# Normalized token tiles turned by a product with the diagonal of their scales

### What is the reference?

```python
def rms_norm(x, g):
    y = x * lax.rsqrt(jnp.mean(x * x, axis=-1, keepdims=True) + RMS_EPS)
    return y * g

# layer 1
h = rms_norm(x, norm_mix_pre);  proj = h @ w_in            # stage 0
...                                                        # attention mixers
x = x + rms_norm(mixed @ w_out, norm_mix_post)
h = rms_norm(x, norm_ffn_pre)                              # stage 1
x = x + rms_norm((silu(h @ w_gate) * (h @ w_up)) @ w_down, norm_ffn_post)
# layer 2
h = rms_norm(x, g_attn_2);  p = h @ w_in_2                 # stage 2
...                                                        # convolutions, attention
x = x + y @ w_out_2
h2 = rms_norm(x, g_ffn_2)                                  # stage 3
x = x + square(relu(h2 @ w_ff1)) @ w_ff2
```

### What does the change do?

A tile is no longer scaled. VectorE writes a 128x128 diagonal of the tile's scales (the identity times the scale of each partition), and the turn is a product of each block of raw rows with that diagonal, which scales and turns at once. The diagonal lies in `acc` or, in stage 0, in `gs`. In stage 0 the squares of a tile are one pass over 1024 columns, so that VectorE adds nothing there and ScalarE waits for its own squares; the first tile's load is issued ahead of that of the identity.

```diff
@@ Kernel
+    def diag(self, stage, i):
+        return self.acc[:, i, 0:P] if stage else self.gs[:, 0, P * i:P * i + P]
@@ SyncProgram.setup
+        self.load("x0_load0", k.x0[:, 0, :], self.x_rows()[:, 0, :])
         self.load("got_ident", k.con[:, 0:first], k.consts[:, 0:first])
-        self.load("x0_load0", k.x0[:, 0, :], self.x_rows()[:, 0, :])
@@ TensorProgram.turn
-        rows = [k.x0, k.acc, k.acc, k.acc][stage][:, i, :]
+        rows = (k.x1 if stage else k.x0)[:, i, :]
...
-            self.wait_ge("scaled_dve", q + 1)
-            self.wait_ge("scaled_act", q + 1)
+            self.wait_ge("diag_made", q + 1)
             for j in range(4):
-                m = self.nc.tensor.transpose(bank[:, P * j:P * j + P], rows[:, P * (4 * half + j):P * (4 * half + j + 1)],
-                                             k.C("ident"))
+                m = self.nc.tensor.matmul(bank[:, P * j:P * j + P], rows[:, P * (4 * half + j):P * (4 * half + j + 1)],
+                                          k.diag(stage, i), start=True, stop=True)
@@ ScalarProgram.x0_squares
-        for n in range(2):
-            self.square(1, i, n, self.k.x0[:, i, HALVES[n]])
+        k = self.k
+        self.wait_ge("squares", self.squares)
+        self.squares += 2
+        scratch = k.gs[:, 1:3, :].rearrange("p n s -> p (n s)")
+        self.act(scratch, k.x0[:, i, :], ACT.Square, accum_out=k.stat[:, 1, 2, i:i + 1]).then_inc(k.sem["squares"], 2)
@@ ScalarProgram.rstd
-        self.wait_ge("sumsq", index + 1)
+        if index < TT:
+            self.wait_ge("squares", 2 * index + 2)
+        else:
+            self.wait_ge("sumsq", index - TT + 1)
@@ ScalarProgram.scale
-        self.rstd(1, i, index)
-        self.wait_ge("rstd", index + 1)
-        self.act(to[:, i, HALVES[1]], rows[:, i, HALVES[1]], ACT.Copy,
-                 scale=k.stat[:, 1, 4, i:i + 1]).then_inc(k.sem["scaled_act"], 1)
+        self.rstd(1, i, rstd_index(stage, i))
@@ VectorProgram.scale
-        self.rstd(1, i, index)
+        if stage:
+            self.rstd(1, i, index)
+        else:
+            self.wait_ge("got_ident", 16)
         self.wait_ge("rstd", index + 1)
-        self.nc.vector.tensor_scalar(to[:, i, HALVES[0]], rows[:, i, HALVES[0]], k.stat[:, 1, 4, i:i + 1], None,
-                                     ALU.mult).then_inc(k.sem["scaled_dve"], 1)
+        self.nc.vector.tensor_scalar(k.diag(stage, i), k.C("ident"), k.stat[:, 1, 4, i:i + 1], None,
+                                     ALU.mult).then_inc(k.sem["diag_made"], 1)
```

More of the change, by code:

```diff
@@ L205 @@
 SEMAPHORES = """got_ident a_turned a_low_made got_con got_vec consts_r x0_load0 x0_load1 x0_load2 x0_load3 raw_load0 raw_load1 raw_load2 w_hi w_lo_dve
-w_lo_pool lin_done lin_act lin_dve squares sumsq rstd_ln rstd scaled_dve scaled_act turned h_hi_made h_lo_made
+w_lo_pool lin_done lin_act lin_dve squares sumsq rstd_ln rstd diag_made turned h_hi_made h_lo_made
 load_alpha zeroed alpha_done gate_dve gate_act attn_raw attn_made kd_turned kd_rows_made upd_done state_made o_raw
@@ L1664, in scale @@
         k = self.k
-        to, rows = [(k.x0, k.x0), (k.acc, k.x1), (k.acc, k.x1), (k.acc, k.x1)][stage]
-        index = rstd_index(stage, i)
-        self.rstd(1, i, index)
-        self.wait_ge("rstd", index + 1)
-        self.act(to[:, i, HALVES[1]], rows[:, i, HALVES[1]], ACT.Copy,
-                 scale=k.stat[:, 1, 4, i:i + 1]).then_inc(k.sem["scaled_act"], 1)
+        self.rstd(1, i, rstd_index(stage, i))
         self.h_free = [None, t, self.last_up, t][stage]
```

### Where does the old version spend its time?

How to read it: one execution, slowest core, us unless ns; L and a number is a source line. 1 busy time by engine, 2 the same in 40 slices (tenths; PEclk the granted TensorE clock), 3 DMA queues, 4 the chain that set the end, 5 groups by cost and what they waited for, 6 DMA issues and landing times.

```text
span 1538.1 us, 17747 instructions
## 1 busy us (share of the span) xinstructions
PE 1478.4 (96%) x7194; PEld 1182.0 (77%) x7194; DVE 702.9 (46%) x1145; ACT 623.9 (41%) x1186; POOL 135.3 (9%) x74
## 2 busy tenths in 40 slices
PE   6999999999999899999999997999899999999998
PEld 5877777666677788888888886877668888888886
DVE  5445443546532654232333345587634533334343
ACT  7333332556433463221313235455665533133222
POOL 0101110110001201010100101010001001000100
PEclk9999999999999999999999998999999999999999
DMA  6332232011121614322323212232103323223221
GB/s 217 101 96 69 69 110 96 32 51 42 55 76 66 215 57 136 104 93 78 112 81 123 82 56 83 82 110 69 41 11 106 105 70 122 69 96 110 96 69 55
DMA packets 38273, 135.01 MB, mean 88 GB/s; under 512 B 4896, under 2 KB 5280, under 8 KB 37936
## 3 DMA queue, kind: packets, MB, share of 16 engines
q1 hardware_dynamic: 38192, 133.88, 26.4%
HBM read 131.76 MB, written 2.10 MB: 87 GB/s over the span
## 4 chain that ended last, share of the span: by engine, by line
PE 87%; DVE 5%; ACT 5%; DMA 1%; issue 1%; POOL 0%; SPq 0%; DVEq 0%; ACTq 0%
PE bank L1226 13%; PE bank L1227 12%; PE bank L1228 12%; PE bank L1278 9%; PE bank L1280 9%; PE bank L1279 9%; PE bank L1259 3%; PE bank L1261 3%; PE bank L1260 3%; PE bank L1467 1%; PE bank L1493 1%; PE bank L1245 1%; PE bank L1246 1%; PE bank L1247 1%; DVE w_lo L2038 1%
## 5 line engine op out<-in xcount | busy, mean ns | idle before, releaser
L1226 PE MATMUL bank<-h_hi,w_hi 128*128 128x512 f32 x848 | 334.3, 394 | 0.8 <-DVE cat L2495 0.7
L1592 ACT ACTIVATE w_hi<-w_raw 128x1024 fp32r<-128x1024 f32 (+2 forms) x227 | 229.8, 1033 | 250.7 <-PE bank L1280 192.6
L1227 PE MATMUL bank<-h_hi,w_lo 128*128 128x512 f32 x848 | 331.3, 391 | 0.0
L1228 PE MATMUL bank<-h_lo,w_hi 128*128 128x512 f32 x848 | 331.2, 391 | 0.0
L2038 DVE TENSOR_TENSOR w_lo<-w_raw,w_hi 128x1024 fp32r<-128x1024 f32 (+1 forms) x182 | 228.6, 1267 | 182.6 <-ACT w_hi L1592 182.6
L2537 POOL TENSOR_TENSOR w_lo<-w_raw,w_hi 128x1024 fp32r<-128x1024 f32 (+2 forms) x45 | 108.1, 2401 | 1066.4 <-ACT w_hi L1592 1066.4
L1226 PEld LDWEIGHTS bank<-h_hi,w_hi 128*128 128x128 f32 x848 | 160.1, 189 | 38.7 <-issue 5.4
L1228 PEld LDWEIGHTS bank<-h_lo,w_hi 128*128 128x128 f32 x848 | 159.8, 188 | 33.8
L1227 PEld LDWEIGHTS bank<-h_hi,w_lo 128*128 128x128 f32 x848 | 159.9, 189 | 32.1
L1278 PE MATMUL bank<-w_hi,f_hi 128*128 128x512 f32 x432 | 168.3, 390 | 0.0
L1279 PE MATMUL bank<-w_hi,f_lo 128*128 128x512 f32 x432 | 168.1, 389 | 0.0
(11 more groups left out here) (256 smaller groups left out, 2031.0 us busy)
## 6 DMA issues: line engine op xcount, KB each, us to landing
w_raw<-in_wstream SPq DMA_DIRECT2D x224, 512.0 KB, 3.3
x<-in_x SPq DMA_DIRECT2D x8, 512.0 KB, 6.7
w_k<-in_w_k SPq DMA_DIRECT2D x1, 2048.0 KB, 8.4
w_v<-in_w_v SPq DMA_DIRECT2D x1, 2048.0 KB, 8.8
w_raw<-in_wstream SPq DMA_DIRECT2D x8, 256.0 KB, 2.6
out<-acc SPq DMA_DIRECT2D x8, 256.0 KB, 2.1
w_raw<-in_wstream SPq DMA_DIRECT2D x2, 444.0 KB, 4.4
con<-in_constants SPq DMA_DIRECT2D x1, 712.0 KB, 10.6
```

The costliest lines, as they stand in the source:

```text
L1226: self.nc.tensor.matmul(o, hi[:, j, cols], in_hi[:, j, :], start=(j == 0), stop=False)
L1227: self.nc.tensor.matmul(o, lo[:, j, cols], in_hi[:, j, :], start=False, stop=False)
L1228: done = self.nc.tensor.matmul(o, hi[:, j, cols], in_lo[:, j, :], start=False, stop=(j == nk - 1))
L1592: return self.nc.scalar.activation(out, in_, function, **how)
```

### What were the times without the change?

| what | value |
|---|---|
| median of 3 runs | 1540.15 us (1537.97 to 1541.89) |
| the profiled execution | 1539.85 us, span 1538.1 us |
| TensorE (PE) busy | 1478.4 us, 96% |
| VectorE (DVE) busy | 702.9 us, 46% |
| ScalarE (ACT) busy | 623.9 us, 41% |
| mean granted clock of TensorE | 0.989 |
| chain that ended last | PE 87%, DVE 5%, ACT 5%, DMA 1% |
| VectorE's scaling, L2090, 128x512 | 16 times, 0.486 us (median) |
| first product of a linear layer starts | 15.99 us |

### Faster or slower?

About level: a run takes 0.31% more time than it did.

The changed kernel took 1544.01 us in the median of 9 runs (1542.78 to 1549.60), the kernel before, beside it, 1539.22 us (1535.47 to 1541.89). The ratio is 1.0031 with an interval of 1.0019 to 1.0044: slower by 0.31%, where 1536.0 us and a gain had been forecast. The profiled execution took 1543.07 us with a span of 1541.3 us, 3.2 us over the span of before.

A forecast was written before the change was run, and what follows sets the result against it. TensorE, busy for 96% of the span, was taken to bound the kernel, so only its waits could give time back: 2.2 + 1.5 + 0.4 = 4.1 us off 1540.15 us gave 1536.0 us, range 1533.0 to 1539.5.

The forecast's parts named there:

- the price of the turn: All turns: a plain f32 product costs the same as a transpose, 134 ns against 140 ns each.
- strongest rival: Turns of 128 blocks: a general product costs twice a transpose, adding 18 us, about 1554 us; chance of slower 0.04.
- 4.1 us from shorter chains before the turns: Start and later normalizations: TensorE waits less for scaled tiles, 2.2 + 1.5 + 0.4 = 4.1 us saved.
- 2.2 at the start: Stage 0: first product some 1.2 us sooner, tile 3's turn another 1.0 us sooner, about 2.2 us.
- 1.9 in the later stages: Three later stages: 1.5 us from exposed turns and perhaps 0.4 us from small waits of other tiles.
- One exposed turn per stage: Three later stages: one exposed turn in each saves about 0.5 us by a short diagonal, 1.5 us together.

### Why was the prediction wrong?

**The step that failed was the price of the turn.** The forecast took a turn by an f32 product to cost what a transpose costs, 134 ns against 140 ns for a block of 128x128. The 134 ns came from the `qkd` product of the first attention, 4.3 us in 32 records of the trace, and each record was taken for one product. But the source issues that product 4 times for each of 4 heads, 16 in all: a plain f32 product leaves two records, and costs 4.3 / 16 = 269 ns. The transposes of `qkd`, issued as often by a loop of the same form, leave 16 records in the same trace:

```profile
L1337 PE MATMUL bank<-con,qkd 128*128 128x128 f32 x16 | 3.0, 320 | 0.0
```

The row was right and was divided by the wrong count. The profile of before held the answer, one look at the loop away. The turns of the changed kernel left 256 records for 128 products.

**The main cause of the 4.8 us is that second instruction of every f32 product, called its second pass here.** The change turned 128 one-pass transposes into 128 two-pass products, 256 records; a tile's turn went from 1.04 us to 1.95 us at full clock, and the turns' busy time from 19.4 to 35.9 us. With only the transpose put back (and the scaling so left out of the result) the changed kernel took 1533.13 us in place of 1544.01 us, 10.9 us less. With only the product put into the kernel before, against the identity on rows scaled as before, it took 1548.73 us against 1540.47 us, 8.3 us more. Both ways the pass alone is worth more than the whole measured loss.

**What the Trainium skill states of the product.** The Trainium skill, "FP8 and Floating Point Precision", section "TensorE Precision Notes", says that true FP32 takes four passes through the array. The trace agrees in time, at four times the step of a one-pass product, if each of the two records is read as two such passes through the array. These rows of the kernel before are TensorE's timeline, steps of the split product with fp32r operands and 256 columns:

```profile
948.00 0.28 PE L1247 MATMUL bank<-h_lo,w_hi 128*128 128x256 f32 x1
948.12 0.28 PE L1245 MATMUL bank<-h_hi,w_hi 128*128 128x256 f32 x1
948.24 0.28 PE L1246 MATMUL bank<-h_hi,w_lo 128*128 128x256 f32 x1
```

One starts 0.12 us after the other, 60 ns for 128 columns, and the plain f32 product takes 1.95 / 8 = 244 ns for 128 columns, 4.1 times that. The type column says f32 for both, so the type alone does not tell them apart. At four such steps, 240 ns, against the 140 ns of a transpose, the forecast would have had its strongest rival as the likeliest case.

**The gains on the other side were real, but not where they had been summed.** The forecast was 4.1 us from shorter chains before the turns, 2.2 at the start and 1.9 in the later stages. With the scaling and its chain replaced as in the change, but the turn left a transpose, the kernel was 7.3 us faster than before (the ratio's interval gives 5 to 9 us). Part of that is the clock: among runs whose mean granted clock was 0.991 the seven of the kernel before average 1538.0 us and the four with the transpose put back 1532.9 us, 5.1 us less. In its trace the last turn of stage 0 starts at 28.30 us in place of 31.73 us, so the start gave 3.4 us where 2.2 us had been summed; TensorE's idle time before the turns of stage 0 fell from 11.4 to 7.4 us. Before the turns of the later stages it fell only from 8.2 to 7.7 us, where 1.9 us had been summed. "One exposed turn per stage" was a wrong reading of the 8.2 us, as the three waits in the kernel before show:

```profile
538.32 1.06 PE L1309 MATMUL bank<-con,acc 128*128 128x128 f32 x8 [1.28 <-ACT acc L1592]
550.60 1.06 PE L1309 MATMUL bank<-con,acc 128*128 128x128 f32 x8 [0.30 <-ACT acc L1592]
940.63 1.94 PE L1309 MATMUL bank<-con,acc 128*128 128x128 f32 x8 [6.61 <-ACT acc L1592]
```

Two lie in stage 1, one of 6.6 us in stage 2 and none in stage 3. With the diagonal and the transpose they are 1.45, 0 and 6.22 us. What is left of the measured gain beyond the start and these waits was not settled.

**Where the pass is paid and where it is hidden.** In stage 3 TensorE waits for nothing before the turns, and each tile costs 0.91 us in full. With stages 1 to 3 alone changed the kernel took 1547.12 us against 1540.47 us, 6.6 us slower. In stage 0 the engine waits for other engines anyway: the product behind the last turn starts at 32.55 us in the kernel before, at 30.73 us in the changed one and at 29.15 us with the transpose put back, so the shorter chain gives 3.4 us there and the pass takes 1.6 us back. With stage 0 alone changed the kernel took 1538.24 us, 2.2 us less, but the interval of that ratio (0.9974 to 1.0004) holds no difference as well, so a gain of the whole kernel is not shown.

**The rival named was the right one.** The forecast named a product at twice a transpose as the way to a slower kernel, priced it at 18 us, and gave it 4 in 100. The measured increase of the turns' busy time was 16.5 us, so the price was near; what it left out is that part of it hides. On the clock it came to 10.9 us, against a gain of 7.3 us; the difference is the 3.6 us by which 1544.01 us lies above the 1540.47 us of the kernel before beside the experiments; beside the changed kernel itself it took 1539.22 us, which gives 4.8 us. The chance of 4 in 100 rested on the miscounted row.

### What carries over to other kernels?

Before the cost of an operation is read from a group of the profile, divide its busy time by the number that the source issues, not by the count of records: where the source's number is the smaller, as with the 16 products in 32 records here, the operation is executed as several instructions. Folding a scale into a transpose that TensorE must do anyway is not free in f32: it trades a little idle-time work on ScalarE and VectorE for a second pass on the engine that is busy for 96% of the span. Here such a fold could pay only where TensorE stands still for the scaling, at best at the start. And look at each wait by itself before a saving is multiplied by the number of stages.

### What did the hardware show unexpectedly?

A transpose of a 128x128 f32 block took 1.04 / 8 = 130 ns at full clock, the f32 product 244 ns, a ratio of 1.9. The Trainium skill, "TensorE: Matmul & The Clock Gate", section "Terms", gives the transpose mode as 4 times faster for FP32. Read as against a plain product, the measured block is short of that here, and the measurement decides.

The weight load grew as well: 147 ns in the mean per record for the transposes of stages 1 to 3 and 203 ns for the product. The rows are the weight loads (PEld) of the kernel before and of the changed one. They overlap the matmuls, and the 1.95 us of a turned tile holds what of them does not.

```profile
L1309 PEld LDWEIGHTS bank<-con,acc 128*128 128x128 f32 x96 | 11.6, 147 | 10.1 <-DVE acc L2090 8.5 <-issue 0.7
```

```profile
L1313 PEld LDWEIGHTS bank<-acc,x 128*128 128x128 f32 x192 | 24.6, 203 | 8.7 <-DVE acc L2097 8.1
```

A diagonal a quarter as wide did not take a quarter of the time on VectorE: 287 ns in the mean for 128x128 against 487 ns for 128x512.

The longer turns at the start also changed the clock level of what follows. These are linear products of the kernel before, of the changed one, and of the kernel before with the product against the identity:

```profile
15.99 0.77 PE L1278 MATMUL bank<-w_hi,h_hi 128*128 128x512 f32 x1 [2.41 <-DVE w_lo L2038]
17.40 0.63 PE L1278 MATMUL bank<-w_hi,h_hi 128*128 128x512 f32 x1
17.83 0.63 PE L1279 MATMUL bank<-w_hi,h_lo 128*128 128x512 f32 x1
```

```profile
15.19 0.40 PE L1282 MATMUL bank<-w_hi,h_hi 128*128 128x512 f32 x1
15.43 0.39 PE L1283 MATMUL bank<-w_hi,h_lo 128*128 128x512 f32 x1
```

```profile
21.82 0.47 PE L1278 MATMUL bank<-w_hi,h_hi 128*128 128x512 f32 x1 [1.58 <-DVE w_lo L2038]
```

The first nine linear products of the kernel before follow each other at 0.43 us, which for 512 columns is the lower of TensorE's two levels, 1.2 GHz; those of the changed kernel at 0.23 us, the upper level. (The granted clock reads 1.00 in both stretches, so here only the steps show it.) All three kernels whose stage 0 turns by the product start them at 0.23 us, the two that scale and transpose there at 0.43 us. Before them the changed kernel's TensorE had been busy without a break from 7.05 to 13.71 us, the other's with two pauses, of 1.45 and 2.41 us. The higher level brought nothing by itself: with the product against the identity the linear products began at 15.89 us at the upper level, then waited 1.58 us for `w_lo`, and the third tile's turn started at 23.44 us, as against 23.48 us in the kernel before.
